# Key projection first in a head turn, the inverse of its system laid over the turn boundary, in a hybrid DeltaNet/S5 block on 8 cores

### What does this kernel compute?

```python
def gated_delta_rule(q, k, v, g, beta):
    ...
    kk = jnp.einsum('nbhid,nbhjd->nbhij', kc, kc)
    tmat = jnp.eye(CHUNK, dtype=q.dtype) + jnp.where(strict, bc[..., :, None] * kk * decay, 0.0)
    u = lax.linalg.triangular_solve(tmat, vc * bc[..., None], ...)
    w = lax.linalg.triangular_solve(tmat, kc * (bc * jnp.exp(gc))[..., None], ...)
    ...
    def step(state, inp):
        u_i, w_i, attn_i, qd_i, kd_i, gl_i = inp
        v_new = u_i - jnp.einsum('bhcd,bhde->bhce', w_i, state)
        o = jnp.einsum('bhcd,bhde->bhce', qd_i, state) + jnp.einsum('bhij,bhje->bhie', attn_i, v_new)
        state = state * gl_i[..., None, None] + jnp.einsum('bhcd,bhce->bhde', kd_i, v_new)
        return state, o

def deltanet_branch(qkv, z, beta_in, a_in, conv_w, a_log, dt_bias, norm_w, w_proj):
    qkv = jax.nn.silu(causal_depthwise_conv(qkv, conv_w)).astype(f32)
    q, k, v = jnp.split(qkv, 3, axis=-1)
    q = l2norm(...) * (DN_HEAD_DIM ** -0.5)
    k = l2norm(k.reshape(b, l, DN_HEADS, DN_HEAD_DIM))
    ...
```

### What does the change do?

In turns 1 to 7 the key projection comes first (units 0 to 15), then q (16 to 23), then v. Keys, gram and system of head t move from the end of turn t to slots 11, 13 and 14. GpSimd's inverse of head t follows at once in its order, ahead of the next turn's offset and weight split. The levels of the head before stand in slots 9 to 19 (they stood in 17 to 22), its transposed inverse in ScalarE's slot 5 (it stood in 13), and its values in slot 18. The convolution of q moves to slot 4 of the next turn, that of v to slots 10 to 16. The system `Nm` gets a second buffer, keys `kn`, `dec7` and the scalings `csc` a third. The store and load of the inverse follow those of the system directly in the queue of transfers. The work itself is the same.

```diff
-            dec7 = [s5(f"dec7{n}", [P, P]) for n in range(2)]
-            kn = [s5(f"kn{n}", [P, NT, P]) for n in range(2)]
+            dec7 = [s5(f"dec7{n}", [P, P]) for n in range(3)]
+            kn = [s5(f"kn{n}", [P, NT, P]) for n in range(3)]
+            N_ = [s5(f"Nm{n}", [P, NT, P]) for n in range(2)]
...
-            SLOT_LEVEL = SUB + 1
-            DECAY_SLOT = 4
-            GATE_SLOT = 4
-            V_TAPS, V_TANH, V_SILU = (2, 6, 8), 9, 11
-            SLOTS = SLOT_LEVEL + 2 * (NL - 1)
+            SLOTS = 3 * NT - 1
+            UNITS_AT = (3, 6, 9, 12, 14, 16, 19, 22, 24, 25, 27, 27, 29, 29, 31, 32, 33, 34, 35, 36, 37, 38, 38)
+            GATE_SLOT, EVEN_SLOT, Q_SLOT, TURNED_SLOT = 2, 2, 4, 5
+            K_EVICT, K_TAPS, K_SILU, KEYS_SLOT, GRAM_SLOT, SYSTEM_SLOT = (3, 6), (6, 7, 8), 9, 11, 13, 14
+            Q_EVICT, DECAY_SLOT, EXP_SLOT, OWN_DECAY_SLOT, HI_SLOTS = 9, 0, (8, 10), 10, (1, 7, 12)
+            LEVEL_R, LEVEL_Y, X2_SLOT = (9, 13, 17), (11, 15, 19), 16
+            V_TAPS, V_TANH, V_SILU, VALUES_SLOT, V_EVICT = (10, 12, 13), 14, 16, 18, 19
...
-                s, j = ("q", u) if u < 8 else ("k", u - 8) if u < 24 else ("v", u - 24)
+                s, j = ("k", u) if u < 16 else ("q", u - 16) if u < 24 else ("v", u - 24)
...
                     for t in [*TILES_TURN0, *range(tile_of_turn(1), TILE_OUT)]:
-                        for h in range(1, HEADS):
-                            if h >= 3 and t == tile_of_turn(h):
-                                store_inverse(h - 3)
-                                load_inverse(h - 3)
+                        for h in range(1, HEADS + 1):
                             if t == tile_of_turn(h) + 2:
                                 if h >= 2:
                                     store_system(h - 2)
                                     load_system(h - 2)
+                                    store_inverse(h - 2)
+                                    load_inverse(h - 2)
                                 load_gate(h - 1)
...
                         for s in range(SLOTS):
+                            if t < HEADS:
+                                if s == KEYS_SLOT:
+                                    keys(t)
+                                elif s == GRAM_SLOT:
+                                    gram(t)
                             if b < HEADS:
-                                if s >= SLOT_LEVEL:
-                                    (level_r, level_y)[(s - SLOT_LEVEL) % 2](b, (s - SLOT_LEVEL) // 2 + 1)
+                                if s == X2_SLOT:
+                                    last_x(b)
+                                elif s == VALUES_SLOT:
+                                    values(b)
+                                if s in LEVEL_R:
+                                    level_r(b, LEVEL_R.index(s) + 1)
+                                elif s in LEVEL_Y:
+                                    level_y(b, LEVEL_Y.index(s) + 1)
                             units(pe, t, units_after(t, s - 1), units_after(t, s))
                             if c >= 0:
                                 chain(c, s + 1)
...
-                        u = units_after(t, SLOTS - 1)
-                        if t < HEADS:
-                            keys(t)
-                            units(pe, t, u, u + 5)
-                            gram(t)
-                            units(pe, t, u + 5, u + 7)
-                            u += 7
                         if c >= 0:
                             own_attention(c)
-                        if b < HEADS:
-                            values(b)
-                        units(pe, t, u, units_of(t))
+                        units(pe, t, units_after(t, SLOTS - 1), units_of(t))
...
-                            if b < HEADS and s == 7:
-                                even_columns(b)
-                            if b < HEADS and s == 13:
-                                turned_inverse(b)
...
+                            if b < HEADS:
+                                if s == EVEN_SLOT:
+                                    even_columns(b)
+                                if s == Q_SLOT:
+                                    tanh(b, "q")
+                                if s == TURNED_SLOT:
+                                    turned_inverse(b)
...
                     for t in range(TURNS):
...
+                        if t < HEADS:
+                            if t:
+                                own_offset(t)
                             split_lo(pool, tile_of_head(t, "v"))
...
+                            if t >= 2:
+                                query_squares(t - 2)
+                            if t + 1 < HEADS:
+                                split_lo(pool, tile_of_turn(t + 1))
+                            if t:
+                                own_decay(t)
+                            if t + 1 < HEADS:
+                                split_lo(pool, tile_of_turn(t + 1) + 1)
                             scalings(t)
...
+                            inverse(t)
...
-                        if h:
-                            dve.wait_ge(r_full[g], (NL - 1) * h)
-                            dve.wait_ge(S["n_moved"], 32 * h - 16)
+                        if h >= 2:
+                            dve.wait_ge(r_full[g], (NL - 1) * (h - 1))
+                            dve.wait_ge(S["n_moved"], 32 * h - 48)
...
+                                if s in K_TAPS:
+                                    conv(t, "k", K_TAPS.index(s))
+                                if s == K_SILU:
                                     silu(t, "k")
+                                if s == SYSTEM_SLOT:
+                                    scalings(t)
+                                    for g in range(NQ):
+                                        system(t, g)
```

More of the change, by code:

```diff
@@ L84 @@
 RING = [t for t in range(NTILES) if not any(t in tiles for tiles in TILES_APART)]
-SPLIT = [n for n in range(TILE_U, TILE_ZB)] + sorted(tile_of_head(t, s) for t in range(HEADS) for s in "qkv")
+SPLIT = [n for n in range(TILE_U, TILE_ZB)] + sorted(tile_of_head(t, s) for t in range(HEADS) for s in "kqv")
 LO_ON_DVE = {TILE_DN + 1}
@@ L1167, in build_program @@
             qsq = s5("qsq", [P, OWN])
-            dec7 = [s5(f"dec7{n}", [P, P]) for n in range(2)]
-            kn = [s5(f"kn{n}", [P, NT, P]) for n in range(2)]
+            dec7 = [s5(f"dec7{n}", [P, P]) for n in range(3)]
+            kn = [s5(f"kn{n}", [P, NT, P]) for n in range(3)]
+            N_ = [s5(f"Nm{n}", [P, NT, P]) for n in range(2)]
             Y = [s5(f"Y{n}", [P, NT, P]) for n in range(2)]
-            vb, N_, X, mb = (s5(n, [P, NT, P]) for n in ("vb", "Nm", "X", "mb"))
+            vb, X, mb = (s5(n, [P, NT, P]) for n in ("vb", "X", "mb"))
             rg = [s5(f"rg{n}", [P, NT, P]) for n in range(2)]
@@ L1220, in a_no @@
                 if stage <= ST_KK:
-                    return stage + (4 * h - 1 if h else 0)
-                return 2 + 4 * h + stage - ST_X2 + (2 if stage == ST_NV and h + 1 < HEADS else 0)
+                    return stage + (4 * h - 2 if h else 0)
+                return min(4 * (h + 1), 4 * HEADS - 2) + stage - ST_X2
             fills = []
@@ L1253, in build_program @@
             units_of = lambda t: (UNITS_HEAD if t < HEADS else 0) + KT * len(blocks_of_turn(t)) + (2 * (HEADS - 1) if t == TURNS - 1 else 0)
-            SLOT_LEVEL = SUB + 1
-            DECAY_SLOT = 4
-            GATE_SLOT = 4
-            V_TAPS, V_TANH, V_SILU = (2, 6, 8), 9, 11
-            SLOTS = SLOT_LEVEL + 2 * (NL - 1)
+            SLOTS = 3 * NT - 1
[5 more added lines that the diff above has]
+            V_TAPS, V_TANH, V_SILU, VALUES_SLOT, V_EVICT = (10, 12, 13), 14, 16, 18, 19
             LAST = NT - 1
             def units_after(t, slot):
-                return min(3 * (slot + 1), slot + 9) if t < HEADS else -(-units_of(t) * (slot + 1) // SLOTS)
+                if slot < 0:
+                    return 0
+                return UNITS_AT[slot] if t < HEADS else -(-units_of(t) * (slot + 1) // SLOTS)
             def blocks_after(t, slot):
@@ L1539, in _ @@
                         if t == 0:
-                            units(pe, t, 8, 24)
-                            units(pe, t, 0, 8)
+                            units(pe, t, 0, 24)
                             units(pe, t, UNITS_HEAD, units_of(t))
@@ L1614, in tanh, with keys @@
                             act.activation(cin[s][:, CONV_K - 1:], acc[:, :], ACT.Tanh, scale=0.5).then_inc(conv_th[s], 1)
[L1616 to L1621, removed]
-                                act.wait_ge(S["c_dve"], 3 * (h - 1))
[L1623 to L1630, removed]
+                    def keys(h, g):
+                        act.wait_ge(a_full[g], a_no(h, ST_NK) + 1)
+                        if g == 0:
+                            if h >= 2:
+                                act.wait_ge(S["c_dve"], 3 * (h - 1))
+                            if h >= 3:
```

(130 more changed lines are left out.)

76 lines of the change are left out of this document (27 added, 49 removed).

### What does the profiler show before the change?

One profiled execution on the slowest core, in us unless ns is written; L12 is line 12 of the kernel. 1 busy time (PEld: TensorE's weight loads), 2 busy tenths in 40 slices (PEclk: granted clock), 3 DMA queues, 4 the chain that ended last, 5 costly groups with the idle time before them and its releaser, 6 DMA issues. The chain is left out here.

```text
span 799.2 us, 9549 instructions; the slowest of 8 cores (779.5 to 799.2 us)
## 1 busy us (share of the span) xinstructions
PE 639.8 (80%) x3402; PEld 488.6 (61%) x3402; DVE 382.1 (48%) x737; ACT 268.5 (34%) x656; POOL 270.4 (34%) x371
## 2 busy tenths in 40 slices
PE   1874799699589929959959959959959959869975
PEld 1431698467256828748848848848848758446532
DVE  1779799592212405615615625615615616415221
ACT  2733503224125522432542542533423513302110
POOL 0128292830021560650560560560650720701000
PEclk9987799799799967977987977989968979979999
DMA  8943000032748440340240240240320420466651
GB/s 249 334 131 102 0 1 1 9 63 81 217 109 276 118 128 28 89 119 14 77 144 2 72 140 10 78 144 1 110 59 1 135 60 2 135 190 192 233 234 56
DMA packets 75265, 82.77 MB, mean 104 GB/s; under 512 B 32657, under 2 KB 60177, under 8 KB 74194
## 3 DMA queue, kind: packets, MB, share of 16 engines
q1 hardware_dynamic: 74416, 81.06, 33.5%
q10 hardware_dynamic: 802, 1.10, 0.4%
HBM read 73.86 MB, written 6.85 MB: 101 GB/s over the span
## 5 line engine op out<-in xcount | busy, mean ns | idle before, releaser
L187 PE MATMUL ps<-hH,wH 128*128 128x512 f32 (+1 forms) x320 | 136.2, 426 | 1.6 <-PEq L1061 1.4
L189 PE MATMUL ps<-hH,wL 128*128 128x512 f32 (+1 forms) x320 | 121.7, 380 | 0.0
L188 PE MATMUL ps<-hL,wH 128*128 128x512 f32 (+1 forms) x320 | 121.3, 379 | 0.0
L182 POOL TENSOR_TENSOR wL<-raw,wH 128x1024 fp32r<-128x1024 f32 x27 | 68.8, 2548 | 103.6 <-ACT wH L177 103.6
L1670 ACT ACTIVATE xs<-ps,cols 128x128 f32<-128x128 f32 x56 | 20.5, 366 | 176.9 <-PE ps L1525 176.9
L1801 POOL TENSOR_TENSOR dec<-dec,cst 128x128 f32<-128x128 f32 x8 | 3.7, 456 | 195.1 <-ACT dec L1648 195.1
L189 PEld LDWEIGHTS ps<-hH,wL 128*128 128x128 f32 x320 | 62.3, 195 | 11.6
L187 PEld LDWEIGHTS ps<-hH,wH 128*128 128x128 f32 x320 | 62.6, 196 | 11.0 <-issue 4.8
L188 PEld LDWEIGHTS ps<-hL,wH 128*128 128x128 f32 x320 | 62.9, 197 | 4.2
L1468 PE MATMUL ps<-Y,Nm 128*128 128x64 f32 x128 | 27.6, 405 | 44.4 <-DMA Y<-turned_image 44.4
L1974 DVE SCALAR_TENSOR_TENSOR state_<-state_,cols,ps 128x128 f32<-128x128 f32 x48 | 16.7, 347 | 84.1 <-PE ps L1529 84.0
(11 more groups left out here) (369 smaller groups left out, 1367.2 us busy)
## 6 DMA issues: line engine op xcount, KB each, us to landing
raw<-in_w_dram SPq DMA_DIRECT2D x63, 512.0 KB, 6.0
xr<-in_x_dram SPq DMA_DIRECT2D x8, 512.0 KB, 12.2
wada<-in_wada_dram SPq DMA_DIRECT2D x4, 1024.0 KB, 12.1
rg<-g_scratch SPq DMA_DIRECT2D x8, 512.0 KB, 5.4
gtan<-in_wgate_dram SPq DMA_DIRECT2D x8, 512.0 KB, 3.7
system_image<-Nm SPq DMA_DIRECT2D x8, 512.0 KB, 4.0
Y<-turned_image SPq DMA_DIRECT2D x8, 512.0 KB, 4.2
X<-inverse_image SPq DMA_DIRECT2D x8, 512.0 KB, 5.2
```

Source lines behind the costliest of these rows:

```text
L182: ins = eng.tensor_tensor(lo, raw_of(t), hi.bitcast(F32), ALU.subtract)
L187: pe.matmul(dst, lh, rh, start=first, stop=False)
L188: pe.matmul(dst, lh, rl, start=False, stop=False)
L189: return pe.matmul(dst, ll, rh, start=False, stop=last)
```

### How fast was the old version?

| | |
|---|---|
| time, median of 3 runs | 798.87 us (797.16 to 799.74) |
| the profiled execution's own time | 800.96 us |
| span of its slowest core (the one profiled) | 799.2 us |
| spans of the 8 cores | 779.5 to 799.2 us |
| TensorE matmul busy | 639.8 us (80%) |
| TensorE weight load busy | 488.6 us (61%) |
| VectorE, ScalarE, GpSimd busy | 382.1, 268.5, 270.4 us |

### Faster or slower?

Faster: a run takes 0.71% less time than it did.

After the change the kernel takes 794.35 us (median of 20 runs) where the kernel before takes 800.17 us (median of 20): the ratio is 0.9929, 95% interval 0.9908 to 0.9951. It is faster, by 0.7%, or about 6 us, where 70 us were forecast.

A forecast was written before the change was run, and what follows sets the result against it. TensorE, held by the inverse, bounds a head turn: 59.4 us less 8.7 idle and 5.8 clock gives 45, plus 4 to 5 taken back about 49.5. Over seven turn intervals that saves 70 of 798.9 us: 729 us, between 703 and 768.

The forecast's parts named there:

- only 4 to 5 us would have to be taken back: Per head turn, taken back from the best case for key path, ScalarE's wait and Y's late arrival, giving about 49.5 us.
- best case of 45 us a turn: Head turn with 8.7 us of idle time and 5.8 us of clock loss both gone.
- 8.7 us of idle time: TensorE in one head turn: matmuls busy for 51.1 of 59.8 us, the rest idle.
- 5.8 us that the halved clock cost: Head turn's work from 476.4 us on: 11.6 us at half rate would be about 5.8 at full clock.
- the key path: Eviction, three convolution taps, tanh, keys and gram, now close before the system; part of the 4 to 5 us taken back.
- ScalarE's order: ScalarE still waits for the inverse in slot 5 of the turn; part of the 4 to 5 us taken back.
- The two old waits: TensorE's idle time per turn: 5.0 us for Y, 2.6 us for a state step behind ScalarE's transposed inverse.
- The path of the inverse: From a head's system store to its levels, 30.7 us, during which TensorE would have some 31 us to do.
- Turns 8 and 9: The turns after the seven turn intervals counted for the gain; claimed to keep their length.
- The prediction's rival: Head turns: TensorE waits at several places, clock at half for longer, turn 62 us, about 817 us; chance of slower 0.07.

### Why was the prediction wrong?

The prediction said 729 us, between 703 and 768; measured were 794.35 us, a ratio of 0.9929 (0.9908 to 0.9951). The direction was right, the size was not: a head turn was to fall from 59.4 to about 49.5 us. In the mean of the eight cores over five turns (the whole ones between the system stores of heads 2 and 7) it fell from 58.3 to 58.0 us; the turn that the 59.4 us were read from was one of the longer ones. The direction itself came true by luck: most of the 6 us gained lie behind the head turns, where no change was forecast.

**What it had right.** TensorE bounds the head turns, and idle time in them costs clock as well. In the kernel after the change, needless matmuls put into the three places where TensorE waits brought the time from 794 to 766 us: the granted clock over 250 us of head turns went from 0.86 to 0.98, and a turn from 58.0 to 53.1 us, though more was computed. The Trainium skill says of this, in "TensorE: Matmul & The Clock Gate", Part 1, that the array's clock is throttled unless recent activity releases it, with the two levels of 1.2 and 2.4 GHz; these traces agree, with rows of 0.50 and 1.00 and nothing lasting between them, and with the 28 us that the added matmuls alone give back.

**The step that failed: that only 4 to 5 us would have to be taken back.** The prediction's best case of 45 us a turn had none of the 8.7 us of idle time left, and none of the 5.8 us that the halved clock cost. Of these 14.5 us it took back 4 to 5, for the key path and ScalarE's order. What had to be taken back was nearly all of it, in both terms:

- *Idle time.* In the mean of five turns and eight cores 6.1 us a turn were left of 8.9. The two old waits (for Y, 5.0 us, and for the state step behind ScalarE, 2.6 us) gave way to five smaller ones: the second level on VectorE 1.7 us, the state step behind the first convolution tap of the keys 1.6, Y 1.6, the squares of the keys 1.1, the convolved keys 0.5 (sums of 9.9, 9.7, 9.3, 6.5 and 3.1 us over six turns).
- *Clock.* It came back nowhere. The waits now lie at two places in the turn, and behind each the clock was granted at half for some 7 us of solid work; before, it fell at one place, and more than 4 of the 16 us at half rate were waiting anyway. In the mean the matmuls of a turn, the same work, ran for 51.9 us where they had run for 49.4.

Together: 2.8 us of idle time less and 2.5 us more for the same matmuls a turn. **This is the main cause of the small gain: the waits were moved and split, not removed, and the halved clock came with them, now over work and not in part over waiting.** That the clock follows the idle time in the kernel before as well is shown by needless matmuls put into its own two waits: its clock stays at 1.00, a turn takes 54.2 us, the whole 774.8 us. With the clock kept in both kernels the new order is worth about 9 us of 775, measured on two chips and with unequal numbers of needless matmuls (22 and 33 a turn).

**Why the idle time stayed.** The prediction named the key path but gave it no size of its own. From the first of the three taps, right behind the eviction of the projected keys, over tanh and the product to the keys it takes 9 us (465.8 to 474.7 us in one turn of the kernel in which the two earlier waits, for Y and for the state step, were taken away), and TensorE has only about 5 us of work in that time. Three runs, on the kernel after the change, show that it sets the sum of the waits. With the transposed inverse earlier and the state step ahead of the taps, the two waits before the first level vanished, 4.3 us a turn appeared at the keys, and the time was 801.8 us, no better than before the change (ratio 0.9972 to 1.0037). With five units of the value projection moved ahead of the keys on top of that, the wait fell to 0.9 us, a turn to 54.3 us, and the time to 770.9 us. And with GpSimd's weight split, which the change put beside the second tap, cut short there instead, that tap took 1.28 us in place of 3.2, the wait fell to 2.4 us, and the time to 783.3 us (its ratio to the kernel before, 0.966 to 0.994, is loosely known). Means of the five turns and eight cores, us a turn:

| kernel | turn | idle | matmuls busy | granted clock |
|---|---|---|---|---|
| before | 58.3 | 8.9 | 49.4 | 0.88 |
| after the change | 58.0 | 6.1 | 51.9 | 0.87 |
| after, transposed inverse earlier | 55.7 | 5.9 | 49.7 | 0.91 |
| the same, state step ahead of the taps too | 59.3 | 6.8 | 52.5 | 0.84 |
| the same, and the weight split cut short | 55.8 | 5.3 | 50.5 | 0.89 |
| or, in its place, five value units earlier | 54.3 | 4.8 | 49.6 | 0.91 |

Taking away the earlier waits left about 6 us idle; only what shortened or filled the key path brought it clearly lower. Between the last five rows the clock makes more difference than the idle time: the same matmuls run for 49.6 to 52.5 us.

The split holds the tap up: the split ran from 466.99 to 469.37 us, the tap began at 467.25 and ended 1.1 us after the split. The split itself was not slowed, with 2.38 us there and 2.37 to 2.40 us elsewhere in that kernel's head turns. The Trainium skill, in "SBUF — State Buffer", section "Who interferes with whom", says that a VectorE instruction with two SBUF inputs contends with a GpSimd instruction that reads SBUF, as its second input comes through a read interface that the two share, and that the order of issue decides which of them blocks. The trace agrees: the split began first, and what the tap has left after it, 1.1 us, is nearly its undisturbed 1.28 us.

**The path of the inverse was read as if it ran by itself.** The prediction kept its 30.7 us and asked only whether TensorE had as much to do meanwhile. In the new order GpSimd ends the inverse 16.6 us after the system's store, 7 us earlier than before (469.6 - 445.8 = 23.8 us in the turn read for the prediction). But ScalarE transposes it only at slot 5, 12.8 us later, behind steps of the state chain that wait for TensorE (171.5 us of ScalarE's idle time over the span stand before them); so the first level began 36 us after the store, and Y was waited for. With the transposition alone moved to slot 2 that wait vanished, and the time was 781.5 us (ratio to the kernel before 0.9720 to 0.9787).

**Turns 8 and 9 did not keep their length.** They were to keep it, but what follows the last head unit fell from 118.0 to 112.9 us in the mean of the eight cores, about 5 of the 6 us gained. The traces give a reason, which no run tested by itself: before, a weight load stood in the transfer queue behind the store of the last inverse (issued at 699.6 us on the profiled core), and TensorE waited 10.0 us for weights; after, the store goes out at 683.7 us and the wait is 3.7 us.

**The slower side.** The prediction's rival, one loop of keys, inverse and levels with the clock at half for longer and a turn of 62 us (817 us), had the mechanism that came true in part: TensorE does wait at several places, and more of its work runs at half clock. But the idle time fell by as much as that cost, so a turn did not get longer.

### What carries over to other kernels?

Before a saved wait is counted, follow the next path that ends at the same engine, sum it from the rows and set it against the work that the engine has meanwhile; here the keys' 9 us against 5 us of matmuls decided, and no row of TensorE's waits in the kernel before shows it. Count the clock as a second cost of the places where TensorE waits, and look for its falls place by place: two waits next to each other cost one fall a turn, the smaller ones in their stead, at two places, cost two, and 0.9 us left at the keys cost none. Filling the gaps with needless matmuls is a cheap test of how much of a loss is clock, here at least 28 us of 794, as the added matmuls take time themselves.

### What was not expected of the hardware?

More work made the kernel faster: 22 needless matmuls a turn took the kernel after the change from 794 to 766 us, and 33 a turn took the kernel before to 0.9665 of its time (0.9604 to 0.9727). A higher busy share was no sign of a gain: from 400 to 650 us matmuls were busy for 208.4 us before and 219.1 us after, with the same clock of 0.86 to 0.87 and nearly the same time. And one tap on VectorE went from 1.28 to 3.2 us because a 2.4 us instruction of GpSimd had begun a quarter of a microsecond earlier.
